# Rows of an expert asked for on the queue of the weights instead of on another

## The chip, the cores and the metric

The kernel runs on one core of a Trainium2 chip. The core has a matrix engine (TensorE, PE in the profile), a vector engine (VectorE, DVE), a scalar engine (ScalarE, ACT), a general one (GpSimd, POOL) and a fifth one that here only issues transfers (SyncE, SP). Transfers between the chip's memory (DRAM) and the core's own memory (SBUF, 128 partitions) are done by 16 DMA engines that all queues share. An engine asks for a transfer on its own queue: SP's is q1 in the profile, ACT's is q10. The metric is the time of one execution in microseconds (us), the median of several runs. Before the change it is 1864.18 us (three runs, 1861.59 to 1865.84).

## The reference

Two layers over 512 positions of width 1024. Layer 0 mixes with an RWKV-7 recurrence and a pooling, layer 1 with differential attention. Behind each mixer stands a mixture of experts, the part that matters here:

```python
g_idx = argmax(softmax(x @ w_group + b_group))          # 1 of 4 groups
top_v, top_i = top_k(e_logits of that group, 2)         # 2 of its 8 experts
wts = softmax(top_v) * g_w
# each token is sent to its two experts
y_expert = (silu(xb @ w_gate[e]) * (xb @ w_up[e])) @ w_down[e]
x = x + sum over the two experts of wts * y_expert
```

There are 32 experts in each layer. An expert's gate and up are 1024 x 512 float32 and its down is 512 x 1024, 2 MiB each and 6 MiB together. A final RMSNorm ends the kernel.

## The kernel before

The expert phase of a layer (`experts` in each engine's block) goes through all 32 experts, in order, with room for 64 tokens each. Tokens beyond 64 are done in an extra loop at its end. GpSimd first scatters the normalised tokens into the DRAM table `expert_rows` (`xp`), 64 rows of 1024 for each expert. After that, for each expert e:

- its 64 rows (256 KiB) are brought into `rows[e % 2]`, a tile of 64 partitions x 1024 in SBUF (partitions 0 to 63). There are two such tiles;
- TensorE turns them (`block_transposes`, L1004 and L1006), and ACT copies the result to `xT` (L2030);
- TensorE multiplies with gate and up (`mm_in`, L1013 and L1014; both run side by side, one in each half of the array), first with the first half of the weights and then with the second;
- ACT, VectorE and TensorE make the hidden values (L2027, L1611, L1614, L1019 and L1021, L2033);
- TensorE multiplies with down (`mm_down`, L1027), ACT and VectorE split the result into two rounded parts (L2036, L1617), TensorE spreads it over the tokens (`combined`, L1035), and VectorE adds it to `x_sb` (L1626).

The steps of neighbouring experts overlap. On TensorE, step e is: gate and up of e, a part of the combining of e - 2, the transposes of e + 1, down of e - 1, the hidden transposes of e, and the rest of the combining of e - 2.

Weights lie in six slots of SBUF of 2 MiB, three for even and three for odd experts, so the weights of two experts are held. SP asks for all of them (`experts_sp`), each matrix in two halves of 1 MiB (128 partitions x 8 KiB). A half waits until its slot is free: the first halves of gate and up for e wait for the first halves of the matmuls of e - 2 (`s_uph`), the second halves for their end (`s_up`), and down's halves likewise (`s_dnh`, `s_down`). SP's order is gate and up of e, down of e - 1, gate and up of e + 1, down of e, and so on; the loop over pairs of experts is L638.

The rows are asked for by ACT (`load_rows`, L2066): those of experts 0, 1 and 2 before the first step, those of expert e + 3 in step e, right behind ACT's copy of the turned rows of e + 1, which frees the tile. TensorE waits for `s_rows` before it turns them.

In the orders shown below, `first_slot`, `second_slot`, `third_slot` and `shared_scratch` hold weights, `scratch<-expert_rows` is a load of rows.

Of the kernel before, what the change touches and what calls it, by code (L numbers as in the profile page):

```python
# [41 lines left out]
EXPERTS = 32  # L42
# [3 lines left out]
TB = 64  # L46
# [99 lines left out]
def build(nc, a, consts, ropes, out):  # L146
    at, _ = constant_table()
    xp = nc.dram_tensor("expert_rows", [SLOTS, D], F32, kind="Internal").ap()
    ctx = ExitStack()
    with ctx:  # L150
# [3 lines left out]
        def sem(name):  # L154
            return ctx.enter_context(nc.semaphore(name))
# [171 lines left out]
        s_rows = [sem(f"rows_loaded{i}") for i in range(2)]  # L327
        s_xt = sem("block_transposed")
# [25 lines left out]
        def wait_extra(eng, l, what, b, i=0):  # L354

            name, per, at_ = EXTRA_MARKS[what]
            eng.wait_ge(s_ov[l][name], b * per + at_ + i)
# [71 lines left out]
        def slot_w(s, c=NC):  # L429
            return slot(s).rearrange("p (c n) -> p c n", c=c)  # L430
# [68 lines left out]
        rows = [S2[0:TB, o + D * i:o + D * i + D] for i in range(2)]  # L499
# [61 lines left out]
        def expert_slot(e, k):  # L561

            return 3 * (1 - e % 2) + k
# [30 lines left out]
        def experts_sp(sp, l):  # L594

            def load_half(e, par, n, k, second):

                srcs = [a["moe_w_gate"][l, bass.ds(e, 1)].rearrange("o (p c) n -> (o p) c n", c=NC),
                        a["moe_w_up"][l, bass.ds(e, 1)].rearrange("o (p c) n -> (o p) c n", c=NC),
                        a["moe_w_down"][l, bass.ds(e, 1)].rearrange("o (p c) n -> (o p) c n", c=4)]  # L600
                s, c = expert_slot(par, k), (NC if k < 2 else 4)
                part = slice(c // 2, c) if second else slice(0, c // 2)
                if not (isinstance(n, int) and n == 0):
                    sp.wait_ge((s_up if k < 2 else s_down) if second else (s_uph if k < 2 else s_dnh), EXPERTS * l + e - 1)
                sp.dma_start(slot_w(s, c)[:, part, :], srcs[k][:, part, :]).then_inc(s_rest[2 * (k // 2) + par] if second else s_full[s], 16)

            def load_one(e, par, n, k):
                for second in (False, True):
                    load_half(e, par, n, k, second)

            if l == 0:
                sp.wait_ge(s_yav, 4)
                for k in range(3):
                    load_one(0, 0, 0, k)
                load_one(1, 1, 0, 2)
                sp.wait_ge(s_clp, A_CHUNKS)
                load_one(1, 1, 0, 0)
                sp.wait_ge(s_om, 8)
                load_one(1, 1, 0, 1)
            else:  # L620
                load_one(0, 0, 0, 1)
                sp.wait_ge(s_ov_, 4 * H)
                load_one(0, 0, 0, 2)
                sp.wait_ge(s_om, 16)
                load_one(0, 0, 0, 0)
                sp.wait_ge(s_cl, 64)
                load_one(1, 1, 0, 0)
                load_one(1, 1, 0, 1)
                load_one(1, 1, 0, 2)
            def load_in(e, par, n):  # L630
                for second in (False, True):
                    for k in range(2):
                        load_half(e, par, n, k, second)

            load_in(2, 0, 1)
            load_in(3, 1, 1)
            load_one(2, 0, 1, 2)
            with sp.Fori(2, EXPERTS // 2) as i:  # L638
                load_in(2 * i, 0, i)
                load_one(2 * i - 1, 1, i - 1, 2)  # L640
                load_in(2 * i + 1, 1, i)
                load_one(2 * i, 0, i, 2)
            load_one(EXPERTS - 1, 1, EXPERTS // 2 - 1, 2)


# [1165 lines left out]
        def _(act):  # L1811
# [213 lines left out]
            def tanh_half(par):  # L2025

                return act.activation(th[par], GU[0:TB, :], ACT.Tanh, scale=0.5)  # L2027

            def block_copy(par):
                return act.activation(xT[par], XTB.rearrange("p (c t) -> p c t", c=NC), ACT.Copy)  # L2030

            def hidden_copy(par):
                return act.activation(hT[par], HTB[:, 0:4 * TB].rearrange("p (c t) -> p c t", c=4), ACT.Copy)  # L2033

            def expert_rounded(par):
                return act.activation(eR[par], YB, ACT.Copy)  # L2036

            def experts(l):
                B = EXPERTS * l
                act.wait_ge(s_rt, 2 * l + 1)  # L2040
                gd = S2[:, rt0 + 16 + 128 + 4:rt0 + 16 + 128 + 4 + 16]
                act.activation(gd, gd, ACT.Exp).then_inc(s_re, 1)
                act.wait_ge(s_rt, 2 * l + 2)
                e2 = S2[:, e2_at:e2_at + 4]
                act.activation(e2, e2, ACT.Exp).then_inc(s_re, 1)

                def xround(e, par):
                    act.wait_ge(s_xt, B + e + 1)
                    if not (isinstance(e, int) and e <= 1):
                        act.wait_ge(s_up, B + e - 1)  # L2050
                    block_copy(par).then_inc(s_xr, 1)

                def hround(e, par):
                    act.wait_ge(s_ht, B + e + 1)
                    if not (isinstance(e, int) and e <= 1):
                        act.wait_ge(s_down, B + e - 1)
                    hidden_copy(par).then_inc(s_hr, 1)

                def tanh(e, par):
                    act.wait_ge(s_up, B + e + 1)  # L2060
                    if not (isinstance(e, int) and e <= 1):
                        act.wait_ge(s_h1, B + e - 1)
                    tanh_half(par).then_inc(s_th, 1)

                def load_rows(e, par):
                    act.dma_start(rows[par], xp[bass.ds(TB * e, TB), :]).then_inc(s_rows[par], 16)  # L2066

                def eround(e, par):
                    act.wait_ge(s_down, B + e + 1)
                    if not (isinstance(e, int) and e <= 1):  # L2070
                        act.wait_ge(s_cm, 4 * (B + e - 1))
                    expert_rounded(par).then_inc(s_er, 1)

                act.wait_ge(s_disp, 16 * 2 * NT * (l + 1))
                load_rows(0, 0)
                load_rows(1, 1)

                act.wait_ge(s_sb, l + 1)
                act.activation(slot_row, bank67.rearrange("p a b -> p (a b)"), ACT.Copy).then_inc(s_sfb, 1)

                def step(e, par, first=False, last=False, rows_left=True):

                    tanh(e, par)
                    if not last:
                        xround(e + 1, 1 - par)
                    if rows_left:
                        load_rows(e + 3, 1 - par)
                    if not first:
                        eround(e - 1, 1 - par)
                    hround(e, par)  # L2090

                xround(0, 0)
                load_rows(2, 0)
                step(0, 0, first=True)
                step(1, 1)
                step(2, 0)
                with act.Fori(1, EXPERTS // 2 - 2) as i:
                    step(2 * i + 1, 1)
                    step(2 * i + 2, 0)
                step(EXPERTS - 3, 1, rows_left=False)  # L2100
                step(EXPERTS - 2, 0, rows_left=False)
                step(EXPERTS - 1, 1, last=True, rows_left=False)
                eround(EXPERTS - 1, 1)
                v = s_ov[l]

                act.wait_ge(s_down, B + EXPERTS)
                n = act.value_load(extra_tab[0:1, 0:1], min_val=0, max_val=EXTRA)
                with act.If(n > 0):
                    with act.Fori(0, n) as b:
                        wait_extra(act, l, "xt", b)  # L2110
                        block_copy(0).then_inc(v["act"], 1)
                        wait_extra(act, l, "up", b)
                        tanh_half(0).then_inc(v["act"], 1)
                        wait_extra(act, l, "ht", b)
                        hidden_copy(0).then_inc(v["act"], 1)
                        wait_extra(act, l, "down", b)
                        act.wait_ge(s_cm, 4 * (B + EXPERTS))
                        expert_rounded(0).then_inc(v["act"], 1)
                        wait_extra(act, l, "er", b)
                if l == 0:  # L2120
                    router_weights(1)
# [218 lines left out]
```

## Time and profile before

| | |
|---|---|
| median of three runs | 1864.18 us |
| time of the profiled execution | 1855.11 us |
| its span, first to last instruction | 1853.3 us |
| TensorE busy | 1616.4 us, 87% |
| VectorE busy | 895.1 us, 48% |
| ACT busy | 404.1 us, 22% |
| GpSimd busy | 167.2 us, 9% |
| moved by DMA | 486.24 MB, mean 262 GB/s |
| SP's queue, q1 | 452.07 MB |
| ACT's queue, q10 | 18.16 MB |
| mean granted clock of TensorE | 0.945 |

The expert phases run from about 416 to 940 us and from about 1290 to 1815 us, some 56% of the span. The rest are the mixers, the norms and the routing. The page of the profile divides the span into 40 slices of 46 us; for each it gives the busy share of every engine in tenths (9 is 90% or more), the share of the DMA engines, and the rate.

### The profile page before, as it was taken

What the parts mean: (1) busy time and instruction counts of PE and PEld (TensorE: products, weight loads), DVE (VectorE), ACT (ScalarE), POOL (GpSimd) and SP (SyncE); (2) the same over time, 40 slices, a digit from 0 to 9 for tenths busy, and PEclk for the clock granted to TensorE, in tenths of its full rate; (3) what the DMA queues carried; (4) which work ended last, traced back from release to release, by engine and by line L of the source; (5) the groups of instructions that cost most, each with busy time, mean ns of one, the idle gap of its engine ahead of it and who ended that gap; (6) DMA issues with size and microseconds to landing.
All of it is one profiled execution on the core that took longest, in us unless ns stands there. A gap on an engine that the chain in (4) does not pass through costs nothing.

```text
span 1853.3 us, 28446 instructions
## 1 busy us (share of the span) xinstructions
PE 1616.4 (87%) x10904; PEld 913.7 (49%) x10904; DVE 895.1 (48%) x1238; ACT 404.1 (22%) x837; POOL 167.2 (9%) x184
## 2 busy tenths in 40 slices
PE   6997878948999899999969997893999889888896
PEld 5675876724444433344447764581444344433442
DVE  3365353452555454554553446534355455444554
ACT  4642112211111111111132235521111111111111
POOL 3463221320000000000010001102000000000000
PEclk9998889979999999999989999896999999999997
DMA  7711000548999999999932230017999999999993
GB/s 258 263 46 58 4 3 17 229 157 300 391 396 395 401 401 398 398 397 399 418 102 72 91 136 1 1 52 280 343 395 395 394 395 395 403 397 394 392 380 146
DMA packets 95256, 486.24 MB, mean 262 GB/s; under 512 B 20269, under 2 KB 21805, under 8 KB 44142
## 3 DMA queue, kind: packets, MB, share of 16 engines
q1 hardware_dynamic: 82222, 452.07, 62.3%
q10 hardware_dynamic: 10144, 18.16, 3.5%
q0 software_dynamic: 2816, 14.94, 2.0%
q8 instruction: 55, 0.90, 0.2%
q14 instruction: 19, 0.16, 0.0%
HBM read 462.34 MB, written 22.81 MB: 262 GB/s over the span
## 4 chain that ended last, share of the span: by engine, by line
PE 48%; DMA 35%; DVE 7%; issue 3%; ACT 2%; POOL 2%; SPq 2%; DVEq 0%; POOLq 0%; ACTq 0%; PEldq 0%
DMA second_slot<-in_moe_w_up 34%; PE bank_pair L750 15%; PE bank_pair L1013 12%; PE bank_pair L1027 4%; PE bank_pair L732 4%; PE bank_pair L1035 3%; SPq L672 1%; DVE stat L1755 1%; PE bank_pair L1226 1%; POOL expert_rows L2275 1%; PE bank_pair L1006 1%; PE bank_pair L1215 1%; PE bank_pair L1019 1%; PE bank_pair L1246 1%; DVE x_sb L1626 1%
## 5 line engine op out<-in xcount | busy, mean ns | idle before, releaser
L1626 DVE SCALAR_TENSOR_TENSOR x_sb<-bank_pair,scratch,x_sb 128x1024 f32<-128x1024 f32 x260 | 321.7, 1279 | 17.7 <-PE bank_pair L1035 15.0
L1013 PE MATMUL bank_pair<-shared_scratch,scratch 128*64 128x512 f32 x528 | 243.5, 608 | 33.6 <-DMA shared_scratch<-in_moe_w_up 31.3
L1013 PE MATMUL bank_pair<-first_slot,scratch 128*64 128x512 f32 x512 | 231.7, 598 | 33.5 <-DMA second_slot<-in_moe_w_up 33.5
L1014 PE MATMUL bank_pair<-shared_scratch,scratch 128*64 128x512 f32 x528 | 243.5, 608 | 0.0
L1611 DVE SCALAR_TENSOR_TENSOR small_scratch<-small_scratch,bank_pair 64x512 f32<-64x512 f32 x65 | 44.3, 681 | 412.2 <-ACT small_scratch L2027 412.2
L1014 PE MATMUL bank_pair<-second_slot,scratch 128*64 128x512 f32 x512 | 231.7, 598 | 0.0
L1035 PE MATMUL bank_pair<-scratch_r 64*128 64x512 f32 x1040 | 191.3, 424 | 9.1 <-DVE x_sb L1626 7.7
L2027 ACT ACTIVATE small_scratch<-bank_pair 64x512 f32<-64x512 f32 x65 | 38.5, 593 | 571.7 <-PE bank_pair L1014 571.7
L1013 PEld LDWEIGHTS bank_pair<-shared_scratch,scratch 128*64 128x64 f32 x528 | 69.1, 139 | 186.6 <-issue 135.0
L1035 PEld LDWEIGHTS bank_pair<-scratch_r 64*128 64x128 f32 x1040 | 115.8, 191 | 78.4 <-issue 51.8
L1013 PEld LDWEIGHTS bank_pair<-first_slot,scratch 128*64 128x64 f32 x512 | 65.5, 136 | 179.9 <-issue 125.2
L1027 PE MATMUL bank_pair<-shared_scratch,small_scratch 128*64 128x512 f32 x528 | 122.3, 605 | 0.5 <-ACT small_scratch L2033 0.5
L1027 PE MATMUL bank_pair<-third_slot,small_scratch 128*64 128x512 f32 x512 | 116.9, 598 | 0.0
L1617 DVE TENSOR_TENSOR scratch_r<-bank_pair,scratch_r 128x512 fp32r<-128x512 f32 x65 | 44.9, 691 | 126.3 <-ACT scratch_r L2036 126.3
L750 PE MATMUL bank_pair<-scratch_r,second_slot_r 128*128 128x512 f32 x288 | 95.7, 410 | 3.2 <-DVE scratch L1335 2.9
L750 PE MATMUL bank_pair<-scratch_r,third_slot_r 128*128 128x512 f32 x256 | 87.0, 411 | 0.8 <-PE bank_pair L750 0.6
L2036 ACT ACTIVATE scratch_r<-bank_pair 128x512 fp32r<-128x512 f32 x65 | 38.9, 598 | 204.2 <-PE bank_pair L1027 204.2
L750 PE MATMUL bank_pair<-third_slot_r,scratch_r 128*128 128x512 f32 x256 | 81.0, 398 | 0.9 <-PE bank_pair L750 0.9
L2223 POOL TENSOR_TENSOR second_slot_r<-first_slot,second_slot_r 128x512 fp32r<-128x512 f32 x48 | 66.3, 1389 | 108.3 <-ACT second_slot_r L1838 107.7
L1014 PEld LDWEIGHTS bank_pair<-shared_scratch,scratch 128*64 128x64 f32 x528 | 69.1, 139 | 0.0
L750 PEld LDWEIGHTS bank_pair<-scratch_r,second_slot_r 128*128 128x128 f32 x288 | 57.4, 199 | 21.5 <-issue 4.5
L1006 PEld LDWEIGHTS bank_pair<-cst,scratch 64*128 64x128 f32 x455 | 65.9, 223 | 0.0
(320 smaller groups left out, 2383.2 us busy)
## 6 DMA issues: line engine op xcount, KB each, us to landing
shared_scratch<-in_moe_w_gate SPq DMA_DIRECT2D x64, 1024.0 KB, 25.2
shared_scratch<-in_moe_w_up SPq DMA_DIRECT2D x64, 1024.0 KB, 27.3
shared_scratch<-in_moe_w_down SPq DMA_DIRECT2D x64, 1024.0 KB, 27.6
third_slot<-in_moe_w_down SPq DMA_DIRECT2D x64, 1024.0 KB, 27.5
first_slot<-in_moe_w_gate SPq DMA_DIRECT2D x64, 1024.0 KB, 25.2
second_slot<-in_moe_w_up SPq DMA_DIRECT2D x64, 1024.0 KB, 27.2
scratch<-expert_rows ACTq DMA_DIRECT2D x64, 256.0 KB, 7.3
first_slot<-in_a_w_in SPq DMA_DIRECT2D x16, 512.0 KB, 9.0
```

Source lines behind the costliest of these rows:

```text
L732: ins = pe.matmul(out_of(h, s), l_of(h, s), r_of(h, s), start=True, stop=True)
L750: ins = pe.matmul(o_, l_, r_, start=(first and k == 0), stop=(last and k == 2))
L1006: ins = pe.transpose(XTB[:, TB * c:TB * c + TB], cut[:, c, :], ident[0:TB, 0:TB])
L1013: pe.matmul(o_[0:TB, :], xT[par][:, c, :], gate_w[:, c, :], start=(c == 0), stop=(c == NC - 1))
L1014: ins = pe.matmul(o_[TB:2 * TB, :], xT[par][:, c, :], up_w[:, c, :], start=(c == 0), stop=(c == NC - 1))
L1027: ins = pe.matmul(YB[TB * half:TB * half + TB, :], hT[par][:, c, :], w[:, c, 512 * half:512 * half + 512], start=(c == 0), stop=(c == 3))
L1035: ins = pe.matmul(bank_pair[2 + i % 2][:, half, :], chosen[par][r, P * i:P * i + P], (eR, eL)[rest][par][r, :], start=(rest == 0), stop=(r ...
L1611: return dve.scalar_tensor_tensor(out=h1[par], in0=th[par], scalar=1.0, in1=GU[0:TB, :], op0=ALU.add, op1=ALU.mult)
L1617: return dve.tensor_tensor(eL[par], YB, eR[par], ALU.subtract)
L1626: return dve.scalar_tensor_tensor(out=x_sb[:, i, :], in0=bank_pair[2 + i % 2].rearrange("p a b -> p (a b)"), scalar=expert_wts[:, i, bass. ...
L2036: return act.activation(eR[par], YB, ACT.Copy)
L2223: pool.tensor_tensor(aL[g % 4][:, 0:w], a_weights(g), aR[g % 4][:, 0:w], ALU.subtract).then_inc(s_clp, 1)
```

## The change

Three of the 32 loads of rows in each layer stay on ACT (experts 0, 1 and 2). The other 29 move to SP. SP asks for the rows of expert e + 1 right behind the second halves of gate and up for e. A new wait stands before it (`s_xt`), until TensorE has turned the rows of e - 1, which lay in the same tile. SP's loop over pairs now ends one pair earlier, and the last pair is written out behind it, without the rows of an expert 32. ACT's steps lose the load, and its loop takes in the steps that were written out only because they had no rows left to load.

```diff
+            def load_rows(e, par):
+
+                sp.wait_ge(s_xt, EXPERTS * l + e - 1)
+                sp.dma_start(rows[par], xp[bass.ds(TB * e, TB), :]).then_inc(s_rows[par], 16)
+
+            def two_experts(i, last=False):
                 load_in(2 * i, 0, i)
+                load_rows(2 * i + 1, 1)
                 load_one(2 * i - 1, 1, i - 1, 2)
                 load_in(2 * i + 1, 1, i)
+                if not last:
+                    load_rows(2 * i + 2, 0)
                 load_one(2 * i, 0, i, 2)
+
+            load_in(2, 0, 1)
+            load_rows(3, 1)
+            load_in(3, 1, 1)
+            load_rows(4, 0)
+            load_one(2, 0, 1, 2)
+            with sp.Fori(2, EXPERTS // 2 - 1) as i:
+                two_experts(i)
+            two_experts(EXPERTS // 2 - 1, last=True)
             load_one(EXPERTS - 1, 1, EXPERTS // 2 - 1, 2)
...
-                def step(e, par, first=False, last=False, rows_left=True):
+                def step(e, par, first=False, last=False):
 
                     tanh(e, par)
                     if not last:
                         xround(e + 1, 1 - par)
-                    if rows_left:
-                        load_rows(e + 3, 1 - par)
...
-                with act.Fori(1, EXPERTS // 2 - 2) as i:
+                with act.Fori(1, EXPERTS // 2 - 1) as i:
                     step(2 * i + 1, 1)
                     step(2 * i + 2, 0)
-                step(EXPERTS - 3, 1, rows_left=False)
-                step(EXPERTS - 2, 0, rows_left=False)
-                step(EXPERTS - 1, 1, last=True, rows_left=False)
+                step(EXPERTS - 1, 1, last=True)
```

SP, the body of its loop over pairs of experts in layer 0, before the change (lines from L638 on):

```order
L605 DMA shared_scratch<-in_moe_w_gate 128x2048
L605 DMA shared_scratch<-in_moe_w_up 128x2048
L604 REGISTER_ALU
L605 ISA
L605 DMA third_slot<-in_moe_w_down 128x2048
L605 ISA
L605 DMA third_slot<-in_moe_w_down 128x2048
```

The same place after it:

```order
L605 DMA shared_scratch<-in_moe_w_gate 128x2048
L605 DMA shared_scratch<-in_moe_w_up 128x2048
L638 ISA
L638 DMA scratch<-expert_rows 64x1024
L604 REGISTER_ALU
L605 ISA
L605 DMA third_slot<-in_moe_w_down 128x2048
L605 ISA
L605 DMA third_slot<-in_moe_w_down 128x2048
```

Between the second halves of gate and up and the two halves of down of the expert before stands one more load.

ACT, one step in the body of its loop, before the change (L2027 is the tanh, L2030 the copy of the turned rows, L2036 the rounding of an expert's output, L2033 the copy of the hidden values):

```order
L2030 ACTIVATE scratch<-bank_pair 128x512
L2066 ISA
L2066 DMA scratch<-expert_rows 64x1024
L2071 ISA
L2036 ACTIVATE scratch_r<-bank_pair 128x512
L2033 ACTIVATE small_scratch<-bank_pair 128x256
```

And after it, where every line of ACT's has a number 14 higher:

```order
L2044 ACTIVATE scratch<-bank_pair 128x512
L2085 ISA
L2050 ACTIVATE scratch_r<-bank_pair 128x512
L2047 ACTIVATE small_scratch<-bank_pair 128x256
```

The load is gone from between the copy of the turned rows and the rounding.

## Rows read from the trace of the kernel before

**Rows 1.** The page, part 2: 40 slices; TensorE, DMA share, rate.

```profile
PE   6997878948999899999969997893999889888896
DMA  7711000548999999999932230017999999999993
GB/s 258 263 46 58 4 3 17 229 157 300 391 396 395 401 401 398 398 397 399 418 102 72 91 136 1 1 52 280 343 395 395 394 395 395 403 397 394 392 380 146
```

**Rows 2.** The chain of waits: start us, length us, what held it.

```profile
471.35 3.58 PE bank_pair L1027 x16
486.07 3.58 PE bank_pair L1027 x16
...
559.51 28.74 DMA second_slot<-in_moe_w_up
...
855.54 28.60 DMA second_slot<-in_moe_w_up
...
890.02 3.58 PE bank_pair L1027 x16
904.93 3.58 PE bank_pair L1027 x16
...
1433.51 28.83 DMA second_slot<-in_moe_w_up
...
1731.02 29.00 DMA second_slot<-in_moe_w_up
```

**Rows 3.** Windows: length, busy us of each engine, clock, DMA share, GB/s.

```profile
440.00:460.00 20.00, 20.00 (x103) 8.77 (x99) 7.05 (x9) 3.36 (x6) 0.00 (x0) 1.00 1.01 400
...
540.00:870.00 330.00, 300.14 (x1570) 133.21 (x1568) 163.21 (x180) 43.50 (x80) 0.00 (x0) 1.00 1.01 399
1410.00:1740.00 330.00, 299.99 (x1570) 133.34 (x1568) 164.73 (x182) 43.47 (x80) 0.00 (x0) 1.00 1.01 396
890.00:920.00 30.00, 30.00 (x154) 12.38 (x155) 16.49 (x19) 4.35 (x8) 0.00 (x0) 1.00 1.01 422
```

**Rows 4.** ACT's request at 610.77; rate in 610 to 620 us, slices of 0.25.

```profile
610.77 0.49 ACTq L2066 DMA_DIRECT2D scratch<-expert_rows  x1
...
GB/s 426 426 328 459 459 426 459 295 459 492 393 426 328 459 492 393 492 295 410 492 164 246 262 262 246 328 164 279 229 328 262 426 426 459 459 295 459 426 459 459
```

**Rows 5.** Rate in 415 to 425 us, slices of 0.25; rows alone from 417.75.

```profile
GB/s 360 361 82 49 0 0 0 0 0 0 0 262 246 213 311 213 328 246 148 131 0 0 0 0 0 0 0 0 0 0 0 131 0 229 377 229 82 0 0 0
```

**Rows 6.** The tile `expert_rows`: ns min/median/max of an issue; time to landing.

```profile
L2066 ACTq DMA_DIRECT2D scratch<-expert_rows x64: 472/481/615, 416.5 to 1749.4; - x64
...
DMA to landing us min/median/max: 3.3/7.3/22.2
```

**Rows 7.** Instructions in time, one expert: start, length, engine, line, idle before.

```profile
693.24 0.48 ACTq L2066 DMA_DIRECT2D scratch<-expert_rows  x1
...
696.61 0.60 ACT L2036 ACTIVATE scratch_r<-bank_pair 128x512 fp32r<-128x512 f32 x1 [3.01 <-PE bank_pair L1027]
...
703.53 0.64 PE L1013 MATMUL bank_pair<-shared_scratch,scratch 128*64 128x512 f32 x1 [1.54 <-DMA shared_scratch<-in_moe_w_up]
...
706.59 0.59 PE L1014 MATMUL bank_pair<-shared_scratch,scratch 128*64 128x512 f32 x1
...
708.15 0.46 PE L1004 MATMUL bank_pair<-cst,scratch 64*128 64x64 f32 x2
...
709.30 3.65 PE L1027 MATMUL bank_pair<-third_slot,small_scratch 128*64 128x512 f32 x16
...
714.82 0.64 PE L1013 MATMUL bank_pair<-first_slot,scratch 128*64 128x512 f32 x1
```

**Rows 8.** SP's requests of the same stretch.

```profile
707.36 0.33 SPq L605 DMA_DIRECT2D shared_scratch<-in_moe_w_gate  x1
707.79 1.89 SPq L605 DMA_DIRECT2D shared_scratch<-in_moe_w_up  x1
711.41 3.62 SPq L605 DMA_DIRECT2D third_slot<-in_moe_w_down  x2
718.66 0.33 SPq L605 DMA_DIRECT2D first_slot<-in_moe_w_gate  x1
```

More of the change, by code:

```diff
@@ L633, in load_in @@
                         load_half(e, par, n, k, second)
[L635 to L638, printed above, removed]
+            def load_rows(e, par):
+                sp.wait_ge(s_xt, EXPERTS * l + e - 1)
+                sp.dma_start(rows[par], xp[bass.ds(TB * e, TB), :]).then_inc(s_rows[par], 16)
+            def two_experts(i, last=False):
                 load_in(2 * i, 0, i)
+                load_rows(2 * i + 1, 1)
                 load_one(2 * i - 1, 1, i - 1, 2)
                 load_in(2 * i + 1, 1, i)
+                if not last:
+                    load_rows(2 * i + 2, 0)
                 load_one(2 * i, 0, i, 2)
+            load_in(2, 0, 1)
[6 more added lines that the diff above has]
+            two_experts(EXPERTS // 2 - 1, last=True)
             load_one(EXPERTS - 1, 1, EXPERTS // 2 - 1, 2)
```

## The prediction

> **What bounds the kernel now.** I read the table of 40 slices first: in the two expert phases (slices 10 to 19 and 29 to 39) the DMA row stands at 9 and the GB/s row near 400, while TensorE has gaps [rows 1]. The execution profiled took 1855.11 us around a span of 1853.3 us.
>
> The chain of waits then says what sets the pace. From 559.51 to 855.54 us it steps from one landing of an up half to the next of the same buffer nine times: 296.03 / 9 = 32.89 us for two experts, 16.45 for one. In layer 1 it is (1731.02 - 1433.51) / 18 = 16.53 us [rows 2]. Where TensorE alone sets the pace, at the start of the phase, an expert takes 486.07 - 471.35 = 14.72 us [rows 2]. So in the middle of both phases the queue is the bound, with 1.7 to 1.8 us for each expert, and only what the DMA engines have to do is worth anything.
>
> What do they do? An expert is 6 MiB of weights (6.291 MB) and 0.262 MB of rows. In the last experts of a phase, whose rows are all there, the rate is 422 GB/s; in the middle it is 399 (layer 0) and 396 (layer 1) [rows 3]. At 422, the weights take 6.291 / 0.422 = 14.91 us, which is also the step of the chain there (904.93 - 890.02 = 14.91) [rows 2]. So one load of rows costs 16.45 - 14.91 = 1.54 us in layer 0 and 16.53 - 14.91 = 1.62 us in layer 1, where its bytes alone, at 422 GB/s, would cost 0.62. The slices of 0.25 us from 610 us on show it: ACT asks at 610.77, and from 615.0 us on eleven slices stand at 164 to 328 GB/s, 252 in the mean, where about 420 goes before and after [rows 4]. That is a dip of 2.75 us, once an expert.
>
> Is that the mixing of two queues, or the rows themselves? Just before each phase the queue of the weights is empty, and two loads of rows run alone: nine slices of 0.25 us with 262 to 131 GB/s, 0.524 MB in some 2.25 us [rows 5], so 233 GB/s and 1.1 to 1.2 us for one, with the time of the last packets. Most of the price is therefore the rows' own; 0.3 to 0.5 us of it comes only beside weights of the other queue.
>
> The Trainium skill has a reason for it (SBUF — State Buffer, "Door 1: The DMA port swizzle"): partitions 0 to 63 reach only 8 of 16 ports, some 218 GB/s. The rows lie in partitions 0 to 63; the trace agrees with its 233. By that rule about 1.2 us is the floor for a load of rows on any queue.
>
> **The change part by part.** ACT loses 29 of its 32 row loads in each layer, SP gets them: 58 in all. Bytes, packets, increments and the buffers stay.
>
> ACT: each issue took 481 ns [rows 6]. After it ACT waits 3.0 us for TensorE's down matmuls (693.24, then 696.61) [rows 7], so the gain is 0; without that cover it would be 58 x 0.48 = 28 us.
>
> SP: one more wait and one more issue for each expert. The wait is for the turned rows of expert e - 1, and stands between the last half of gate and up for e (which waits for the matmuls of e - 2) and the halves of down for e - 1 (which wait for the first half of down of e - 3). TensorE does these in that same order: L1014 ends near 707.2, the transposes start at 708.15, L1027 at 709.30 [rows 7]. SP's issue of up runs to 707.79 + 1.89 = 709.68, when the transposes are done [rows 7, 8]; so SP stands at no event that it would not have stood behind a moment later: 0 us. Behind the new wait are queued the two halves of down. SP is held while issuing: 3.62 us for two halves, where a gate half takes 0.33 [rows 8], as it is when the queue takes no more. With the rows in it this ends at most 1.6 us later, at 716.6, and its next work comes at 718.66. The queue is some 28 us deep (a landing of 28.6 us [rows 2]) and cannot run dry: 0 us.
>
> Who waits for the rows now? Take the expert whose last up half lets TensorE start at 703.53 [rows 7]. With the change the next things in line are the rows (c us), two halves of down (1.049 / 0.422 = 2.48 us each) and the first halves of gate and up (4.97). With c = 1.4:
> - rows at 704.9, wanted by the transposes at 708.15: 3.2 us to spare;
> - down at 707.4 and 709.9, wanted at 709.30 and half of its 3.65 us later, 711.1: 1.2 us to spare (now 2.6);
> - first halves of gate and up at 714.9, wanted at 714.82, and the second halves 4.97 later, at 719.9; TensorE needs 3.6 us for the first ones and has 1.4 to spare.
> So none of them becomes late, and the pace stays 14.91 + c.
>
> What changes is c. In the middle of a phase the rows now come later in the order than before by two experts, but the last rows (expert 31) still go before the weights of expert 31, so the sum of bytes ahead of the last weights is the same, and only c counts, 29 times in each layer. The queue is busy from about 440 us on [rows 3], so the 29 count also where TensorE still sets the pace.
>
> The cost of rows behind weights in one queue isn't in the trace. Bounds: 0.62 us (bytes at 422 GB/s) from below; from above 2.75 us, the length of the dip, if nothing fills it any more. The nearest rows are the loads alone, 1.2 us, and those beside the other queue, 1.54 and 1.62. I take the middle, 1.4: in one queue there are no alternating packets, but the 16 engines are not in step, so one's rows still meet another's weights at the destination. Saved: 29 x (1.54 - 1.40) + 29 x (1.62 - 1.40) = 4.1 + 6.4 = 10.4 us. The profiled execution would be 1855.1 - 10.4 = 1844.7; the median shown is 9.1 us above that execution, so against the median: 1864.2 - 10.4 = 1853.8 us. (The bounds: 1.2 gives 29 x 0.76 = 22 us less; 0.62 gives 29 x 1.92 = 56 less; 2.75 gives 29 x 2.34 = 68 more.)
>
> **Rivals.** 1. *No change: the rows cost the same on any queue.* For it: the 16 engines are shared, the packets are the same, and most of the price shows when they run alone. Against: the 0.3 to 0.5 us that only the mix shows. Time 1864.2. The Trainium skill states this rule (DMA: Bandwidth & Descriptors, "Issuing engines are not separate DMA queues"): transfers interleave on the same engines, whoever asks; another queue saves issue time only. The trace agrees as to the issue, and shows a dip beside the other queue that is deeper than the loads alone.
>
> 2. *Slower: the rows hold up their queue.* Engines kept at a full destination by the rows have no second queue to go on with, and the weights of the other partitions behind them wait too. The third rows of layer 0, alone and from a cold start, took six slices, 1.5 us [rows 5]; with one weights packet per engine behind them (16 x 8 KB at 422 GB/s, 0.31) c = 1.8: 29 x (0.26 + 0.18) = 12.8 us more, 1877.0. It decides from c = 1.58 on. Against: in the dip weights are slowed as well, so the second queue seems to be no help now.
>
> 3. *Full rate.* If the dip were wholly the mix, c = 0.62: 56 us less, 1808. Against it stand the loads alone at 233 GB/s.
>
> 4. *The change doesn't do what it says*, SP's wait ends late and rows come after the transposes. It needs 3.2 us more delay; where that is, the gap shows as a wait for the rows in each expert. I give it no chance of its own; it is in the slower one.
>
> **How the numbers follow.** Forecast 0.54, no change 0.28, slower 0.13, full rate 0.05. This kernel tells a change from none at about 0.2%, 3.7 us. The forecast's own range is c from 1.2 to 1.52, 1842 to 1861; a part of 0.04 of it lies within 3.7 us. Faster: 0.50 + 0.05 = 0.55; same: 0.28 + 0.04 = 0.32; slower 0.13. The range that leaves out 2 in 10 takes the forecast's own whole, the no-change case with the 2 us that the runs vary by, and the nearest part of the slower case: 1842 to 1868.
>
> **What would show it.** Right: the chain steps by 32.6 us for two experts in both layers (now 32.9 and 33.1); dips in the rate once an expert, shorter than now; 399 and 396 GB/s become some 402; the time from issue to landing of the rows rises from 7.3 us [rows 6] to near 28; TensorE still waits only for up halves; ACT's idle time is the same. Wrong: TensorE waiting for the rows or for down; a step of the chain of 33 us or more (c as before, or larger); a phase whose DMA row falls below 9.

## The result, and the profile after

The change makes the kernel slower: 1932.68 us (median of 4 runs, 1925.05 to 1953.18) against 1862.88 us (the kernel before, now of 4 runs); the ratio is 1.040, with a 95% interval of 1.031 to 1.049. The forecast was 1853.8 us, some 10 us less than before, with a range of 1842 to 1868. The execution profiled took 1925.05 us with a span of 1923.4 us, 70.1 us above the one of before.

The page of the changed kernel: TensorE, DMA share and rate in 40 slices (of 48 us now), then two of its queues, then four rows of its last part (KB of a transfer, median us from issue to landing).

```profile
PE   6997789849988888888879998793999898888886
DMA  8620000649999999999821230116999999999973
GB/s 270 243 66 24 4 3 27 274 173 387 378 371 373 379 373 369 372 374 376 330 68 70 88 132 1 44 78 231 399 372 382 379 389 375 373 374 379 386 295 132
...
q1 hardware_dynamic: 86862, 467.28, 65.4%
q10 hardware_dynamic: 5504, 2.95, 0.7%
...
shared_scratch<-in_moe_w_gate SPq DMA_DIRECT2D x64, 1024.0 KB, 23.6
shared_scratch<-in_moe_w_up SPq DMA_DIRECT2D x64, 1024.0 KB, 29.5
...
second_slot<-in_moe_w_up SPq DMA_DIRECT2D x64, 1024.0 KB, 29.0
scratch<-expert_rows SPq DMA_DIRECT2D x58, 256.0 KB, 28.3
```

The rows did move: 15 MB went from q10 to q1, and 58 loads are SP's, which land 28.3 us after their issue. The DMA row of the expert phases still reads 9, as in [rows 1], so the engines are busy there throughout. But the rate under it is some 374 GB/s where it was near 400. The bound is the same, and it has become slower.

The chain of the changed kernel, two even-numbered steps of each layer (start, length):

```profile
626.31 28.94 DMA second_slot<-in_moe_w_up
...
877.99 30.78 DMA second_slot<-in_moe_w_up
...
1475.81 28.63 DMA second_slot<-in_moe_w_up
...
1829.01 28.09 DMA second_slot<-in_moe_w_up
```

Between the landings (start plus length) lie 908.77 - 655.25 = 253.5 us for 14 experts, 18.1 us each, and 1857.10 - 1504.44 = 352.7 us for 20, 17.6 each. Before it was 16.45 and 16.53 [rows 2]. Over the whole phases, from the first row load that TensorE waits for to the last matmul with down, layer 0 went from 924.30 - 416.46 = 507.8 us to 958.84 - 411.65 = 547.2, and layer 1 from 1800.21 - 1290.43 = 509.8 to 1867.43 - 1329.74 = 537.7: 39.4 and 27.9 us more, 67.3 of the 70.1. All the rest of the kernel took 2.8 us more.

Windows of the changed kernel: the middles of both phases, then two stretches at the end of the first one (length, busy time of PE, PEld, DVE, ACT, POOL, clock, DMA share, GB/s).

```profile
560.00:890.00 330.00, 286.95 (x1433) 130.94 (x1429) 150.38 (x166) 40.60 (x75) 0.00 (x0) 0.96 1.01 374
1450.00:1780.00 330.00, 288.78 (x1473) 127.56 (x1470) 153.38 (x170) 40.75 (x75) 0.00 (x0) 0.98 1.01 378
...
930.00:940.00 10.00, 8.28 (x47) 3.83 (x45) 2.83 (x4) 1.20 (x2) 0.00 (x0) 1.00 0.80 318
940.00:950.00 10.00, 9.18 (x49) 3.60 (x47) 5.33 (x6) 0.98 (x2) 0.00 (x0) 1.00 0.84 320
```

From the rate (6.554 MB of an expert over the rate, less 14.91 us for its weights) a load of rows costs 17.52 - 14.91 = 2.6 us in layer 0 and 17.34 - 14.91 = 2.4 us in layer 1, where it cost 1.5 and 1.6. The prediction used the step of the chain in place of the rate. For the kernel before both give the same. Here the chain gives more, 18.1 - 14.91 = 3.2 and 17.6 - 14.91 = 2.7 us. By the rate that is 29 x 1.1 + 29 x 0.8 = 55 us. The rest of the 67 us, some 12, is not in the rate; the chain and the last two rows show where it goes. The pace of 18.1 us times 374 GB/s is 6.77 MB an expert, more than an expert has. So some of the 16 engines run ahead of the one that lands last, expert by expert, and at the end of the phase they stand still while it works off what is left: share 0.80 and 0.84 there, where before the engines are still full at 890 to 920 us [rows 3], close to the end of that phase.

The packets of the trace show this directly. A load of rows is 64 packets of 4 KiB, the only ones between 2 and 8 KB there. Below stands the count of packets in three windows: 614 to 618 us of the kernel before, then 446 to 450 and 843 to 860.2 us of the changed one. Each holds the 64 packets of one load (those under 8 KB less those under 2 KB).

```profile
DMA packets 213, 1.22 MB, mean 305 GB/s; under 512 B 32, under 2 KB 32, under 8 KB 96
...
DMA packets 214, 1.23 MB, mean 307 GB/s; under 512 B 32, under 2 KB 32, under 8 KB 96
...
DMA packets 933, 6.49 MB, mean 377 GB/s; under 512 B 109, under 2 KB 109, under 8 KB 173
```

From the first to the last packet of a load, the kernel before takes about 2.4 us in the middle of the phase, whichever load it is. In the queue of the weights it is 3.1 us at the first load of layer 0 and grows with nearly every load, to some 17 us near the phase's end (1.4 to 14 us in layer 1). The engines come to the same load at moments that lie further and further apart.

The rate in 720 to 730 us, slices of 0.25 us, in the changed kernel:

```profile
GB/s 426 459 295 459 459 459 426 328 426 442 442 393 213 197 262 180 344 311 393 410 377 295 344 426 344 213 262 148 262 279 311 197 295 262 426 508 213 377 410 328
```

From the thirteenth slice on, 22 slices stand at 288 GB/s in the mean, 5.5 us long. With the rows on their own queue the dip had eleven at 252, 2.75 us [rows 4]. The dip is only a little shallower, and it lasts twice as long.

SP's requests of the changed kernel:

```profile
722.28 2.71 SPq L605 DMA_DIRECT2D shared_scratch<-in_moe_w_up  x1
725.20 3.84 SPq L638 DMA_DIRECT2D scratch<-expert_rows  x1
729.28 3.32 SPq L605 DMA_DIRECT2D third_slot<-in_moe_w_down  x2
733.91 0.87 SPq L605 DMA_DIRECT2D first_slot<-in_moe_w_gate  x1
```

SP is held for 3.84 us by the rows here (1.95 us in the median of the 58 loads, 7.2 at most), and goes on nearly without a pause, with gaps of 0.2, 0.2 and 1.3 us; in [rows 8] it has gaps of 1.7 and 3.6 us. Whether that costs something is the first question for the experiments.

### The profile page after: what moved, and what is told of

Same layout as the page of the kernel before. It is cut to its first block, busy times and chain, and to the rows that moved or that the text cites. A ratio compares the mean times of both kernels' runs of the same rounds, so it can differ in the third digit from the quotient of the medians.

```text
span 1923.4 us, 28435 instructions
## 1 busy us (share of the span) xinstructions
PE 1640.7 (85%) x10904; PEld 925.7 (48%) x10904; DVE 894.2 (46%) x1238; ACT 404.4 (21%) x837; POOL 166.1 (9%) x184
## 4 chain that ended last, share of the span: by engine, by line
PE 42%; DMA 38%; DVE 9%; SPq 3%; issue 3%; ACT 2%; POOL 2%; DVEq 0%; POOLq 0%; ACTq 0%; PEldq 0%
DMA second_slot<-in_moe_w_up 33%; PE bank_pair L764 14%; PE bank_pair L1027 11%; DMA shared_scratch<-in_moe_w_up 4%; PE bank_pair L746 3%; PE bank_pair L1041 3%; PE bank_pair L1049 2%; SPq L605 2%; SPq L686 1%; DVE stat L1769 1%; PE bank_pair L1240 1%; POOL expert_rows L2285 1%; PE bank_pair L1229 1%; PE bank_pair L732 1%; DVE x_sb L1640 1%
## 5 line engine op out<-in xcount | busy, mean ns | idle before, releaser
L1027 PE MATMUL bank_pair<-shared_scratch,scratch 128*64 128x512 f32 x528 | 257.6, 638 | 55.9 <-DMA shared_scratch<-in_moe_w_up 53.4
L1027 PE MATMUL bank_pair<-first_slot,scratch 128*64 128x512 f32 x512 | 239.7, 616 | 53.1 <-DMA second_slot<-in_moe_w_up 53.1
L1028 PE MATMUL bank_pair<-shared_scratch,scratch 128*64 128x512 f32 x528 | 258.1, 639 | 0.0
L1028 PE MATMUL bank_pair<-second_slot,scratch 128*64 128x512 f32 x512 | 239.4, 615 | 0.0
L1027 PEld LDWEIGHTS bank_pair<-shared_scratch,scratch 128*64 128x64 f32 x528 | 72.3, 146 | 217.2 <-issue 160.8
L1028 PEld LDWEIGHTS bank_pair<-shared_scratch,scratch 128*64 128x64 f32 x528 | 72.3, 146 | 0.0
L1028 PEld LDWEIGHTS bank_pair<-second_slot,scratch 128*64 128x64 f32 x512 | 67.8, 140 | 1.2
## 6 DMA issues: line engine op xcount, KB each, us to landing
shared_scratch<-in_moe_w_down SPq DMA_DIRECT2D x64, 1024.0 KB, 27.9
scratch<-expert_rows SPq DMA_DIRECT2D x58, 256.0 KB, 28.3
```

The source lines that it names most:

```text
L1027: pe.matmul(o_[0:TB, :], xT[par][:, c, :], gate_w[:, c, :], start=(c == 0), stop=(c == NC - 1))
L1028: ins = pe.matmul(o_[TB:2 * TB, :], xT[par][:, c, :], up_w[:, c, :], start=(c == 0), stop=(c == NC - 1))
```

## The experiments

Three theories after the result. **A**: the cost is at the destination. The rows go to partitions 0 to 63 only, so the 16 engines crowd on half of the partitions, and while that lasts the transfers of all engines are slow. In the queue of the weights the engines come to the rows at different moments, so it lasts longer. **B**: rows cost their queue, wherever they go. **C**: SP, held by the rows, asks for weights too late. All ratios are to the kernel before, run again beside each experiment; its medians there lie between 1852 and 1860 us.

### Rows over all 128 partitions, on SP's queue and on ACT's (sp128, act128)

```diff
-        rows = [S2[0:TB, o + D * i:o + D * i + D] for i in range(2)]
+        rows = [S2[:, o + D * i:o + D * i + FF] for i in range(2)]
...
-  dma_start(rows[par], xp[bass.ds(TB * e, TB), :])
+  dma_start(rows[par], xp[bass.ds(TB * e, TB), :].rearrange("t (h d) -> (t h) d", h=2))
...
+                for c in range(NC):
+                    for h in range(2):
+                        ins = pe.matmul(XTB[TB * h:TB * h + TB, TB * c:TB * c + TB], cut[:, c, :], pick[:, h, :], start=True, stop=True)
```

> The changed kernel with each load of rows spread over all 128 partitions (half a row of 2 KiB in each; TensorE turns them with 16 matmuls of 64 columns for 8). Theory A (the cost is at the destination: rows in partitions 0 to 63 reach only a part of SBUF's write side, and in one queue the 16 engines meet there out of step): a load of rows costs about 0.7 us in place of the 2.6 us that the changed kernel's 374 GB/s gives, so the time falls below the kernel before, to 1810 to 1830 us. Theory B (a load of rows in the queue of the weights is what costs, wherever it goes): about 1930 us, as the changed kernel. Theory C (SP is held while it issues the rows, and the weights are asked for late): about 1930 us.

> The kernel before (rows on ACT's queue) with the same spreading over 128 partitions. Theory A: the 1.5 to 1.6 us of a load of rows fall to about 0.7, so some 48 us less than the kernel before, 1810 to 1830 us, and the same time as with SP's queue. Theory B, with its mixing of two queues as the cost of the kernel before: 1860 us.

Measured: sp128 1833.09 us, ratio 0.987 (0.983 to 0.990); act128 1832.19 us, ratio 0.986 (0.983 to 0.989). Windows of the phase's middle, sp128 and then act128:

```profile
560.00:880.00 320.00, 320.00 (x2061) 150.58 (x2059) 167.55 (x185) 44.46 (x82) 0.00 (x0) 1.00 1.02 420
```

```profile
560.00:880.00 320.00, 320.00 (x2073) 151.14 (x2072) 167.54 (x185) 45.04 (x83) 0.00 (x0) 1.00 1.02 420
```

The same bytes through the same queue, and the rate is 420 GB/s: a load of rows costs 6.554 / 0.420 - 14.91 = 0.7 us at most. The queue makes no difference any more: 100 us lay between the changed kernel and sp128, and less than 1 between sp128 and act128. B and C fall as explanations of the 70 us. The gain over the kernel before was smaller than expected, since TensorE is the bound now (busy 320 of 320 us). Its turns in sp128, and two steps of the chain there:

```profile
711.75 2.19 PE L1021 MATMUL bank_pair<-cst,scratch 128*64 128x64 f32 x32
...
573.28 3.43 PE bank_pair L1042 x16
588.90 3.44 PE bank_pair L1042 x16
```

2.19 us for the turning of one expert's rows, where it was 709.30 - 708.15 = 1.15 [rows 7], and 588.90 - 573.28 = 15.62 us for an expert where TensorE had set 14.72 [rows 2].

### SP's wait and issue, without the bytes (sp_small)

```diff
+            def small(e, par):
+                sp.wait_ge(s_xt, EXPERTS * l + e - 1)
+                sp.dma_start(unused_rows[:, l, bass.ds(e, 1), :]..., xp[bass.ds(TB * e, TB), 0:4]).then_inc(s_zrows, 16)
```

> The kernel before, its rows on ACT's queue, and beside them SP's new wait and a load at the same place of SP's order that moves only 16 B for each of 64 rows (into a tile that nothing reads). Theory A: no more than 0.1 us for an expert, 1860 to 1870 us. Theory C (SP's wait and issue hold the weights): most of the 70 us, 1910 to 1930. Theory B: as A, since nothing of size stands in the queue.

Measured: 1860.91 us, ratio 1.001 (0.999 to 1.003). The view of the small tile in this kernel (ns min/median/max of an issue):

```profile
L638 SPq DMA_DIRECT2D unused_rows<-expert_rows x58: 497/2440/4590, 432.4 to 1760.3; - x58
```

SP was held for 2.4 us in the median at this place, longer than by whole rows (1.95 in the changed kernel's trace), and it costs nothing that can be told from the noise. C falls a second time. SP being held is here a sign of the bound and not a cost.

### A third queue (pool_rows)

```diff
+                def load_rows(e, par):
+                    pool.wait_ge(s_xt, EXPERTS * l + e - 1)
+                    pool.dma_start(rows[par], xp[bass.ds(TB * e, TB), :]).then_inc(s_rows[par], 16)
+                for e in range(2, EXPERTS):
+                    load_rows(e, e % 2)
```

> The rows (64 partitions) asked for by GpSimd on its own queue, behind the same wait for the turned rows; all 32 of each layer. Theory A: the engines meet the rows at one moment, as with ACT's queue, so 1860 to 1870 us (up to 10 us more for the software queue). Theory B: the same. If the mere absence from ACT costs, it shows here: 1930 us.

Measured: 1853.48 us, ratio 0.998 (0.996 to 1.000). The middle of layer 0:

```profile
560.00:860.00 300.00, 270.69 (x1414) 120.08 (x1416) 146.91 (x162) 39.13 (x72) 9.22 (x18) 1.00 1.01 397
```

A load of rows costs 6.554 / 0.397 - 14.91 = 1.6 us. The rows do as well on GpSimd's queue; ACT's was nothing special.

### Two experts' rows in one load (act_pair)

```diff
-                def load_rows(e, par):
-                    act.dma_start(rows[par], xp[bass.ds(TB * e, TB), :]).then_inc(s_rows[par], 16)
+                def load_two(e):
+                    act.dma_start(both_rows, xp[bass.ds(TB * e, 2 * TB), :]).then_inc(s_rows[0], 16)
...
-                    if rows_left:
-                        load_rows(e + 3, 1 - par)
+                    if rows_left and par == 0:
+                        load_two(e + 2)
```

`both_rows` is one tile of 128 partitions x 1024: the even expert in partitions 0 to 63, the odd one in 64 to 127, where TensorE reads it with the identity of the same partitions.

> The kernel before, but ACT asks for the rows of two experts in one load of 128 partitions x 4 KiB (even expert in partitions 0 to 63, odd in 64 to 127), behind its copy of the odd expert's turned rows; TensorE's work is as before. Theory A (the destination's lower half is what costs): no dip in the rate, 420 GB/s, so 6.55 MB / 0.420 = 15.6 us for an expert where the kernel before takes 16.45 and 16.53; with TensorE at 14.7 below that, 29 x (0.85 + 0.93) = 52 us less, 1800 to 1815 us. Theory B (any load of rows beside or in the queue costs its time): 1855 to 1865 us. If the later request makes TensorE wait for rows, the gain is smaller by that wait, 15 times in each layer.

Measured: 1802.34 us, ratio 0.970 (0.967 to 0.973). It beats both kernels. The middle of each layer, and the rate in 610 to 620 us:

```profile
560.00:860.00 300.00, 292.50 (x1537) 130.89 (x1535) 161.53 (x178) 42.75 (x79) 0.00 (x0) 1.00 1.01 421
1450.00:1750.00 300.00, 292.46 (x1531) 129.77 (x1527) 160.12 (x178) 41.94 (x78) 0.00 (x0) 1.00 1.01 421
...
GB/s 459 377 410 459 410 492 426 360 459 360 492 426 360 459 360 492 426 393 426 426 426 426 426 393 459 426 426 393 426 426 426 426 393 426 426 426 426 426 393 459
```

There is no dip left. The rows cost 6.554 / 0.421 - 14.91 = 0.7 us, their bytes, beside weights from another queue. So the mixing of two queues costs nothing either, where both fill all 128 partitions. TensorE's work is unchanged, and it stays just below its bound (292.5 of 300).

### Odd experts in the upper half (sp_halves, act_halves)

```diff
-        rows = [S2[0:TB, o + D * i:o + D * i + D] for i in range(2)]
+        rows = [S2[TB * i:TB * i + TB, o:o + D] for i in range(2)]
```

> The changed kernel (rows in SP's queue, 64 partitions x 4 KiB each), with the rows of odd experts in partitions 64 to 127 and those of even experts in 0 to 63. Theory A1 (ports alone: each half takes what lands in it, and the other goes on; a queue 28 us deep evens out the halves): a load of rows costs 0.9 to 1.3 us, so 1840 to 1860 us. Theory A2 (while rows meet weights at a destination, all 16 engines slow down, whichever half it is): no gain from the halves, 1925 to 1940 us, as the changed kernel. Theory B: 1930 us.

> The kernel before (rows on ACT's queue) with the rows of odd experts in partitions 64 to 127. Theory A1: a load of rows falls from 1.54 and 1.62 to 0.9 to 1.2 us, 1835 to 1850 us. Theory A2: unchanged, 1855 to 1865 us.

Measured: sp_halves 1930.96 us, ratio 1.042 (1.037 to 1.046); act_halves 1856.37 us, ratio 1.001 (0.998 to 1.003). The middle of layer 0, sp_halves and then act_halves:

```profile
560.00:860.00 300.00, 255.68 (x1301) 114.51 (x1299) 138.01 (x152) 36.33 (x67) 0.00 (x0) 0.98 1.01 372
```

```profile
560.00:860.00 300.00, 271.94 (x1423) 121.14 (x1423) 148.52 (x164) 40.06 (x74) 0.00 (x0) 1.00 1.01 397
```

This is A2: which half it is doesn't matter, and to spread the load over both halves in turn doesn't help, in either queue. If each half had only been busier by the rows it gets, the other would have caught up. The packets of the kernel before say the same: in the dip, from 615 to 617.5 us, each of the 54 packets of weights that start there took 389 to 591 ns, and none of those from 611 to 614 us took more than 321. A load into 64 partitions slows down everything that is in flight.

### A quarter of the bytes (sp_quarter)

The 58 loads of SP bring the first 256 elements of each row; the rest of those rows is left out.

```diff
-                sp.dma_start(rows[par], xp[bass.ds(TB * e, TB), :]).then_inc(s_rows[par], 16)
+                sp.dma_start(rows[par][:, 0:256], xp[bass.ds(TB * e, TB), 0:256]).then_inc(s_rows[par], 16)
```

> The changed kernel with the 58 loads of SP bringing only the first 256 of 1024 elements of each row (1 KiB packets, a quarter of the bytes; the rest of the rows is left out). Theory A: the cost goes by the time that rows hold their destination, a quarter of 2.6 us is 0.65, so 58 x 1.95 = 113 us less than the changed kernel, 1815 to 1830 us. Theory B, with a cost per load for the queue whatever its size: not less than 1890 us.

Measured: 1804.4 us, ratio 0.973 (0.970 to 0.976). The middle of layer 0:

```profile
560.00:860.00 300.00, 293.73 (x1549) 132.40 (x1546) 160.39 (x179) 43.14 (x80) 0.00 (x0) 1.00 1.01 410
```

An expert has 6.357 MB here: 6.357 / 0.410 - 14.91 = 0.6 us for a load, near a quarter of 2.6. It goes by bytes; a fixed price for each load of rows in this queue would have stayed. The gain was larger than expected (128 us from the changed kernel, 113 expected). The expectation left out the drift of the engines, some 12 us, and that has nearly gone here: the packets of a load are spread over 1.7 us at the first of SP's loads and 3.8 at the last.

### Rows in two passages (sp_two, act_two)

```diff
+                sp.dma_start(rows[par][32 * k:32 * k + 32, :], xp[bass.ds(TB * e + 32 * k, 32), :]).then_inc(s_rows[par], 16)
...
+                for second in (False, True):
+                    for k in range(2):
+                        load_half(e, par, n, k, second)
+                    if rows_too:
+                        load_some(e + 1, 1 - par, int(second))
```

> The changed kernel with each of SP's loads of rows cut in two of 32 rows (2 packets of 4 KiB for each engine), one behind the first halves of gate and up, one behind the second. Bytes and packets are the same. Theory S (in one queue the 16 engines reach the rows at different moments, and for as long as any of them writes rows all of them are slow; so each passage of rows through the queue costs by the engines' spread): two passages cost clearly more than one, 3.3 us or more for an expert in place of 2.6, so 1965 us or more. Theory T (the cost goes by the bytes of rows alone, at a higher price per byte in this queue): 2.6 us as before, 1920 to 1940 us.

> The kernel before with each of ACT's loads of rows (the 29 of a layer behind a step) cut in two of 32 rows, asked for some 4 us apart. Theory S: all engines take the rows from the second queue at once, so there is no spread to pay for twice: 1850 to 1865 us. Theory T: 1850 to 1865 us as well. More than 1875 us would say that every separate passage of rows costs extra, whatever the queue.

Measured: sp_two 1924.67 us, ratio 1.038 (1.034 to 1.041); act_two 1852.79 us, ratio 0.998 (0.995 to 1.001). The middle of layer 0, sp_two and then act_two:

```profile
560.00:860.00 300.00, 258.45 (x1305) 115.91 (x1301) 136.21 (x151) 35.74 (x66) 0.00 (x0) 0.98 1.01 375
```

```profile
560.00:860.00 300.00, 272.95 (x1426) 121.14 (x1425) 149.90 (x165) 39.67 (x73) 0.00 (x0) 1.00 1.01 398
```

From these rates a load of rows, in its two parts, costs 2.6 us in SP's queue and 1.6 in ACT's. My theory S missed: two passages cost the queue as much as one. With 32 partitions at a time in place of 64 the price per byte is the same, and it is higher in the queue of the weights.

### Sixteen rows at a time (act_four)

```diff
-                    act.dma_start(rows[par], xp[bass.ds(TB * e, TB), :]).then_inc(s_rows[par], 16)
+                    for k in range(4):
+                        act.dma_start(rows[par][16 * k:16 * k + 16, :], xp[bass.ds(TB * e + 16 * k, 16), :]).then_inc(s_rows[par], 16)
```

> The kernel before with each of ACT's loads of rows cut in four of 16 rows, asked for one right behind the other. Bytes, packets (64 of 4 KiB) and the queue are the same, but all 16 engines now write into 16 partitions at a time. Theory A (how narrow the destination is while the engines meet there): clearly slower than the kernel before; with four engines at each place where there were two, a load of rows costs twice its 1.5 us or more, so 1900 us or more. Rival (the cost goes by bytes of rows in partitions 0 to 63, however they are dealt out): 1850 to 1865 us.

Measured: 1906.53 us, ratio 1.030 (1.026 to 1.034). Windows of the middle of layer 0 and near its end, and two steps of the chain in layer 1:

```profile
560.00:860.00 300.00, 267.59 (x1363) 117.65 (x1361) 141.89 (x157) 38.11 (x70) 0.00 (x0) 0.97 1.02 379
...
930.00:940.00 10.00, 10.00 (x50) 3.46 (x49) 5.11 (x8) 0.68 (x2) 0.00 (x0) 1.00 1.01 421
...
1433.52 28.60 DMA second_slot<-in_moe_w_up
...
1778.19 30.18 DMA second_slot<-in_moe_w_up
```

The same 64 packets of 4 KiB on ACT's queue cost 6.554 / 0.379 - 14.91 = 2.4 us when they go to 16 partitions at a time, 1.5 to 64, and 0.7 to 128 (act_pair). The bytes, the packets and the queue are the same; what is left is how many partitions are written at a time, and that there are four loads for one. Two loads for one cost nothing more (act_two), which speaks for the width as the cost, as A has it, though four loads into all 64 partitions were not run. The time is where A put it; the cost of a load is less than the 3 us that A expected. The price doesn't go evenly with the width: 32 partitions at a time (act_two) cost as much as 64. This kernel has nearly the changed one's rate, and yet it is the faster of the two, 1.030 against 1.040 of the kernel before (the intervals overlap a little; sp_two and sp_halves, at the same rate and in the queue of the weights, have 1.038 and 1.042). Its pace in layer 1 is (1808.37 - 1462.12) / 20 = 17.3 us, times 379 GB/s 6.56 MB, just an expert; and its engines are full at 930 us, where the changed kernel's stood at 0.80. The 64 packets of its loads are spread over about 4 us from the beginning of the phase to its end. So the engines drift apart where narrow loads of rows stand in the queue of the weights, and not where the rows have a queue of their own. In sp128, whose loads stand in the weights' queue but fill 128 partitions, the spread stays at 3.2 us. The drift is the second part of the 70 us, some 12 us of them.

**Where the time of the packets goes.** The mean time of a packet in the middle of layer 0 (560 to 860 us), in ns, from the packets of the traces:

| | rows, 4 KiB | weights, 8 KiB | cost of a load by the rate, us |
|---|---|---|---|
| act_pair (128 partitions) | 163 | 314 | 0.7 |
| kernel before | 219 | 328 | 1.5 |
| changed kernel | 224 | 350 | 2.6 |
| act_four (16 partitions) | 214 | 346 | 2.4 |

An expert has 768 packets of weights over 16 engines. So 350 ns in place of 328 make 768 x 22 / 16 = 1.1 us an expert, which is all of the step from 1.5 to 2.6. The rows' own packets hardly take longer. The rows cost more in the weights' queue because more of the weights are slowed beside them: 14% of the packets of weights took over 400 ns in the changed kernel, 8% before, and none in act_pair.

**Open.** The trace shows the engines meeting the rows one after another, and more of the weights slowed. That the first causes the second fits, but no run here separates it from another reason: the rate stays near 374 GB/s while the spread grows from 5 to 17 us, so the price doesn't follow the spread in proportion. Why the engines drift apart is open altogether.

## Why the prediction was wrong, step by step

- **What bounds the kernel** was right: the DMA engines, in the middle of both phases, with 14.72 us of TensorE below it. 67 of 70 us lie in the expert phases. "Only c counts" was right but for the last point of this list.
- **ACT's part, 0 us**: right. act_two shows that ACT's issues are free in the other direction too: two issues for one, and no change.
- **SP's wait and issue, 0 us**: right as to the cost (sp_small 1.001), wrong as to the size: SP is held up to 7.2 us by one load of rows (1.95 in the median), where at most 1.6 us more was worked out.
- **Nothing becomes late**: right. TensorE waits for rows only twice, as before, at the start of each phase. Busy and idle time of TensorE on the changed kernel's page still name up halves, and down with next to nothing (a mean and the idle time before, with its releaser):

```profile
L1027 PE MATMUL bank_pair<-first_slot,scratch 128*64 128x512 f32 x512 | 239.7, 616 | 53.1 <-DMA second_slot<-in_moe_w_up 53.1
...
L1041 PE MATMUL bank_pair<-third_slot,small_scratch 128*64 128x512 f32 x512 | 117.5, 599 | 0.3 <-DMA third_slot<-in_moe_w_down 0.2
```

- **The cost of rows behind weights in one queue, c = 1.4 us**: this is the step that failed. It was bounded by 0.62 and 2.75, and measured 2.6 and 2.4 by the rate, close under the upper bound; by the step of the chain, as the prediction took it, 3.2 and 2.7, with the drift of the engines in it. I took the middle of 1.2 (rows alone) and 1.58 (rows beside weights), because I read the 0.3 to 0.5 us between them as the price of mixing queues. act_pair shows that mixing has no price (421 GB/s, no dip). What the two rows had in common was the destination, and the difference between them was that weights were in flight to be slowed. The rows of the kernel before therefore gave no reason to place the queue of the weights below the mixed case. The runs put it well above, with 768 packets of weights that take 22 ns longer each, and nothing in the prediction's rows gave that size.
- **The rival "slower"** had the right sign, a mechanism that fits what the traces show though no run singles it out (engines kept at a full destination by the rows, and the weights behind them wait), and even the point from which it decides, 1.58 us. It was priced at 1.8 us from a cold load alone, where nothing else was in flight, and given 0.13.
- **The argument against it**, that weights in the dip are slowed on the second queue as well, so the second queue is no help, was the wrong way round. That weights for all 128 partitions slow down for rows in 64 was the sign that the whole of the traffic pays for the rows; sp_halves and act_halves show it. Nor is the dip beside the other queue deeper than the loads alone, as the no-change rival's text has it (252 GB/s against 233); it is longer, 2.75 us for one load where two alone took 2.25.
- **The rule that all queues share the engines**, the no-change rival, holds for the engines: pool_rows and act128 against sp128 agree with it. It doesn't hold for the time of narrow loads, where the queue made 70 us.
- **The last weights land when the bytes are through**: missed. The sum took the 16 engines as one; 12 us or so of the 70 are left over once the rate is accounted for, and go to engines that stand still at the end of a phase while the one that lags works on.

## What to carry to other kernels

When the DMA engines are the bound, work out first what each kind of transfer costs them beyond its bytes: the bytes of one round over the rate, less the same for a stretch without it. Here that gave 1.5 us for 0.6 us of bytes, and the fix was the shape of the destination (128 partitions in one load, 3% faster), not the queue. Where a transfer to few partitions can't be widened, try it on a queue other than the one that carries the bulk: here that was worth 4%.

## What the hardware showed that I had not expected

- One load of 256 KiB into 64 partitions slows every transfer in flight, also those to the other 64 partitions: about 420 to 250 GB/s for 2.75 us [rows 4]. Each packet of weights then takes 389 to 591 ns for some 315.
- The same 64 packets cost 0.7, 1.5 and 2.4 us by the number of partitions that are written at a time (128, 64, 16); 32 cost as much as 64. In the queue of the weights it is 2.6 for 64.
- Two queues side by side, each with loads over 128 partitions, run at 421 GB/s with no loss.
- The 16 engines of one queue can drift apart: the packets of one load of rows are spread over 3 us at the beginning of a phase and some 17 at its end, and the share is 0.80 there. It was seen with narrow loads in the queue, and hardly with wide ones (3.2 us throughout).
- An issuer held for 2.4 us in the median at each load (sp_small) cost nothing measurable.
